# Half of tile B's convolution branch moved behind tile A's output projection in a two-layer hybrid decoder trunk

**Profile.** One profiled execution on the slowest core, in us unless ns is written; L12 is line 12 of the kernel. 1 busy time (PEld: TensorE's weight loads), 2 busy tenths in 40 slices (PEclk: granted clock), 3 DMA queues, 4 the chain that ended last, 5 costly groups with the idle time before them and its releaser, 6 DMA issues.

```text
span 2589.6 us, 43270 instructions; the slowest of 8 cores (2580.4 to 2589.6 us)
## 1 busy us (share of the span) xinstructions
PE 2390.7 (92%) x15888; PEld 1408.0 (54%) x15888; DVE 903.7 (35%) x1729; ACT 1049.1 (41%) x1984; POOL 246.8 (10%) x471
## 2 busy tenths in 40 slices
PE   1999899899999799989999989988998999999997
PEld 0655455565667454546555545645454565555564
DVE  1155431225531216551033543022554305254412
ACT  2543442354252355263264344235425416442521
POOL 1111010111111010001010000000000100100000
PEclk9999999999999899999999999989999999999999
DMA  8888565879767794337465355566443645744542
GB/s 173 128 135 133 88 98 89 140 117 155 128 101 117 166 160 72 66 66 131 73 101 96 66 95 94 88 143 130 80 92 66 115 82 86 123 76 82 96 80 77
DMA packets 77451, 272.30 MB, mean 105 GB/s; under 512 B 9344, under 2 KB 11648, under 8 KB 77056
## 3 DMA queue, kind: packets, MB, share of 16 engines
q0 software_dynamic: 67248, 244.38, 56.9%
q1 hardware_dynamic: 10000, 25.14, 3.3%
HBM read 504.12 MB, written 13.65 MB: 200 GB/s over the span
## 4 chain that ended last, share of the span: by engine, by line
PE 80%; DVE 6%; issue 5%; DMA 5%; ACT 4%; SPq 0%; DVEq 0%; POOL 0%; ACTq 0%; POOLq 0%
PE pall L533 80%; DMA bigB<-bias 1%; DVE bigB L972 1%; DMA xA<-xin 1%; ACT sqB L854 1%; DVE bigA L972 1%; DVE regB L972 1%; DMA wslot<-w_ff 1%; DVE rD L972 1%; ACT regB L917 1%; DVE tmp L972 1%; DMA xB<-xin 1%; DMA wslot<-w_ada 1%; DVE regA L972 0%; ACT pall L889 0%
## 5 line engine op out<-in xcount | busy, mean ns | idle before, releaser
L533 PE MATMUL pall<-regB,wslot 128*128 128x384 bf16 x3888 | 670.0, 326 | 20.6 <-DVE rD L972 11.7
L533 PE MATMUL pall<-regA,wslot 128*128 128x384 bf16 (+4 forms) x3888 | 643.2, 319 | 14.7 <-DVE rD L972 6.6
L533 PEld LDWEIGHTS pall<-regB,wslot 128*128 128x128 bf16 x3888 | 375.6, 98 | 278.4 <-issue 39.9
L533 PEld LDWEIGHTS pall<-regA,wslot 128*128 128x128 bf16 x3888 | 372.9, 98 | 245.7 <-issue 37.8
L533 PE MATMUL pall<-bigB,wslot 128*128 128x384 bf16 (+1 forms) x2752 | 469.3, 325 | 2.5 <-DVE bigB L972 2.5
L533 PE MATMUL pall<-bigA,wslot 128*128 128x384 bf16 (+1 forms) x2688 | 438.9, 318 | 8.6 <-DMA wslot<-w_ff 5.5
L533 PEld LDWEIGHTS pall<-bigB,wslot 128*128 128x128 bf16 (+1 forms) x2752 | 262.9, 98 | 175.5 <-issue 11.8
L533 PEld LDWEIGHTS pall<-bigA,wslot 128*128 128x128 bf16 x2688 | 262.0, 98 | 162.0 <-issue 14.4
L854 ACT ACTIVATE sqA<-pall 128x384 bf16<-128x384 f32 (+1 forms) x96 | 45.5, 474 | 424.7 <-PE pall L533 424.6
L1273 POOL DMA_DIRECT2D wslot<-w_ff x192 | 101.3, 529 | 942.2 <-PE pall L533 942.2
L841 ACT ACTIVATE bigB<-pall 128x384 bf16<-128x384 f32 x192 | 94.3, 491 | 153.4 <-PE pall L533 153.4
(11 more groups left out here) (117 smaller groups left out, 1709.9 us busy)
## 6 DMA issues: line engine op xcount, KB each, us to landing
wslot<-w_ff POOLq DMA_DIRECT2D x192, 512.0 KB, 6.8
wslot<-w_in POOLq DMA_DIRECT2D x150, 512.0 KB, 8.2
wslot<-w_ada POOLq DMA_DIRECT2D x48, 512.0 KB, 10.3
wslot<-w_brc POOLq DMA_DIRECT2D x24, 512.0 KB, 6.3
wslot<-w_bra POOLq DMA_DIRECT2D x24, 512.0 KB, 6.1
wslot<-w_o POOLq DMA_DIRECT2D x24, 512.0 KB, 7.4
xA<-xin SPq DMA_DIRECT2D x12, 384.0 KB, 15.6
xB<-xin SPq DMA_DIRECT2D x12, 384.0 KB, 7.0
```

The costliest lines, as they stand in the source:

```text
L533: return e.matmul(out, lhsT=lhsT, rhs=rhs, start=start, stop=stop, **kw)
```

**Timings so far.**

- time, median of 3 runs (lowest, highest): 2627.28 us (2592.95, 2881.11)
- profiled execution, its own time: 2591.1 us
- its span on the slowest core (all 8: 2580.4 to 2589.6): 2589.6 us
- TensorE matmul busy: 2390.7 us (92%), 15888 matmuls
- VectorE busy: 903.7 us (35%)
- ScalarE busy: 1049.1 us (41%)
- chain that ended last: TensorE, VectorE, issue, DMA, ScalarE: 80%, 6%, 5%, 5%, 4%
- mean granted TensorE clock, share of full speed: 0.990 to 0.993
- moved by DMA: 272.30 MB, mean 105 GB/s

**Computes.**

```python
# per layer (2 layers), tokens x 1024 features
h = rms_norm(x, g_pre1) * (1 + sc1) + sh1
b_g, c_g, xc, q, k, v, gates = split(h @ w_in)
y_conv = (b_g * short_conv(c_g * xc)) @ w_br_conv          # "brc"
y_attn = window_attention(q, k, v, ...) @ w_br_attn        # "bra"
g_conv, g_attn = split(sigmoid(gates))
mixed = (g_conv * y_conv + g_attn * y_attn) @ w_o          # "wo"
x = x + ga1 * rms_norm(mixed, g_post1)
h2 = rms_norm(x, g_pre2) * (1 + sc2) + sh2
ff = square(relu(h2 @ w_ff1)) @ w_ff2                      # "ff1", "ff2"
x = x + ga2 * rms_norm(ff, g_post2)
```

**Modification.** The first four of tile B's eight convolution-branch projections stay ahead of tile A's attention branch and output projection. The last four come behind them, at the head of the list of B's attention branch and output projection, through which the 13 fills of tile A are spread; that list now has 20 projections where it had 16.

```diff
             S += weave(dense, att, marks[:len(att)])
-            S += eight("brc", B)
+            S += eight("brc", B)[:4]
             S += with_ssq(eight("bra", A) + eight("wo", A), "post1")
-            units = eight("bra", B) + eight("wo", B)
+            units = eight("brc", B)[4:] + eight("bra", B) + eight("wo", B)
             fa = post_fills(A, l, "post1", 1, (A, l, "pre2"))
             S += with_ssq(weave(units, fa, spread(len(units), len(fa))), "post1")
```

**Effect.** Change in run time: -0.77%.

| | before | after |
|---|---|---|
| time, median (lowest) | 2594.82 us (2592.95), 5 runs | 2573.83 us (2572.63), 5 runs |
| ratio to before, 95% interval | 1 | 0.9923 [0.9904, 0.9943] |
| profiled execution, its span | 2591.1, 2589.6 us | 2573.6, 2572.1 us |
| TensorE matmul busy | 2390.7 us | 2386.9 us |

The kernel is 0.77% faster, 20 us of 2594 us, beyond the interval.

What follows compares the result with a forecast made beforehand. TensorE's in-order instruction list, busy 92% of the span, bounds the kernel. Savings of 1.1 + 0.7 + 0.5 = 2.3 us a stretch, six times 14 us, from 2591.1 us gave a forecast of 2579 us, range 2560 to 2620 us.

Steps and rivals of the forecast that it cites:

- two kinds of waits: TensorE's standstills per stretch: sums of A's residual squares arriving early, 2.1 us; B's output-projection sums waiting for ScalarE, 4.2 us.
- nothing would be added: In the moved projections: no new wait, since the later half of the convolution branch has its inputs long before.
- three terms: Savings per stretch: 1.1 us on A's squares, 0.7 us on B's output projections, 0.5 us of pipelining; 2.3 us together.
- the waits for the residual's squares: At the sums of A's squares: the first pair's wait nearly goes, 1.0 us of 2.1 us is kept, 1.1 us saved.
- four extra gatings of 0.56 us: On VectorE, from the moved projections: they use up part of the gain from spacing A's pieces.
- one stop fewer in the output projection: In B's output projection: five, not six, of eight projections are followed by a piece of A, 0.7 us less.
- lost overlap: At each removed TensorE stop: about 0.2 us of pipelining saved, 0.5 us a stretch.
- The other side: Feed-forward weight loads: slots free about 20 us later, each stretch pays a 6.8 us landing, 2618 us; slower by over 2%: 0.04.

**Why the prediction was right.**

**What the gain is.** The measured outcome, 20 us less, comes from spreading tile A's 13 pieces of normalisation over 20 projections instead of 16, so that TensorE, which works its list in order, reaches a sum of squares later than its operand is ready. In the six stretches between A's output projection and A's feed-forward 19.3 us were gained, and 1.8 us lost outside them. With the projections moved and the pieces left where they had been, the kernel took 2593.04 us against 2593.26 us of the kernel before (ratio 1.0001 [0.9989, 1.0013]): the move itself is worth nothing.

**The mechanism.** The prediction said that TensorE's order bounds the kernel in this stretch, that two kinds of waits would shrink (2.1 us per pass for the squares of A's residual, 4.2 us for the squares of B's output projections), and that nothing would be added. The waits shrank as said: 2.1 us became 0.7 us in the pass looked at and about 0.4 us or less in the others, and 4.2 us became 3.3 us. Almost nothing was added, 0.1 to 0.2 us of waiting for B's last merge in five of the six passes. The Trainium skill, "TensorE: Matmul & The Clock Gate", section "Step-by-step: what each phase is for", says that only weight loads are pulled ahead and that the matmuls themselves stay in program order. By that rule a sum that waits holds up the projections behind it, and the trace agrees: in the kernel before nothing of TensorE's runs in the 1.42 us ahead of the first sums.

**The size.** It forecast 14 us, and 20 us came; 2573.83 us lies in its range of 2560 to 2620 us. All three terms were too small. For a pass with the most frequent pattern (from A's output projection to A's feed-forward 43.23 us before, 45.13 us after with 5.20 us of moved projections in it, so 3.30 us gained):

- the waits for the residual's squares were to give back 1.1 us, and gave 1.79 us (1.42 + 0.36 + 0.36 to 0.16 + 0.19). This is the step that missed most. It charged VectorE four extra gatings of 0.56 us, but two of them, back to back, took 1.01 us together, and the merge that had stood ahead of the first residual was no longer there, so the residual began 0.65 us earlier, counted from the start of the same run of projections;
- one stop fewer in the output projection was to give 0.7 us, and gave 0.89 us (4.22 to 3.33 us): one more stop shrank from 0.73 to 0.57 us;
- lost overlap was put at 0.5 us and is what remains, 3.30 - 1.79 - 0.89 + 0.10 = 0.72 us; the 0.10 us is the wait for B's last merge, which grew from 0.40 to 0.50 us. Two stops fewer, at 0.16 us each, make 0.32 us of it. The other 0.40 us is inside the pairs of sums of A's squares, which the prediction didn't count: the four pairs took 2.85 us before and 2.46 us after, since two of them now find their squares ready.

With the projections moved and only the residual's pieces respaced, the kernel took 0.9948 of the time before [0.9932, 0.9965]; with the projections moved and only the one stop in the output projection removed, the stretch shortened by 1.07 us, though the time, ratio 0.9994 [0.9959, 1.0028], couldn't show it. In the pass measured for both, 1.90 + 1.07 = 2.97 us, against the 2.95 us that the whole change gave there.

**Two readings.** The forecast of 2579 us is 14 us below the lowest time, 2592.95 us, and not below the 2591.1 us that it names; from there it would be 2577 us. And the part of the list that it speaks of, B's two projections, lasts 32.7 us (1517.09 to 1549.76 us before); 39 us was the width of the window in which the waits were read, which ends in A's feed-forward. Neither changes the terms.

**Overlap.** A projection's eight matmuls take 1.30 us in a run, 163 ns each. In the kernel after, a projection with its sum of squares takes 1.46 us from start to start where nothing waits, and 2.35 us where the sum waits 0.73 us. So such a stop costs 0.89 us, its idle time and 0.16 us more, where the prediction had about 0.2 us more. The Trainium skill, in the same page's section "Single matmul latency", gives (398 + N)/2.4 ns for one matmul with N columns at full clock; an estimate by that page for 384 columns is 326 ns, 163 ns more than one matmul of a run. The trace has 326 ns and 0.16 us too, but as no independent check: the ends of matmuls are modelled in the profile, and what is measured is the 0.89 us from start to start.

**The other side.** The prediction feared that the feed-forward weights, whose slots come free later, would crowd. The landing time rose from 6.8 to 7.3 us, but TensorE waited 5.4 us for them in all, against 5.5 us before, and never in the six stretches: they had room.

**What it left unsaid.** The move is still needed. When the pieces were respaced in the old order, with nothing moved, the kernel took 2605.23 us (ratio 1.0051): 1.6 us less wait for the squares, 1.9 us more for the last merge, which VectorE could only do after the last residual. At most 1 us of that loss is the waits. The rest is the clock: the six stretches took 12.5 us longer than before, and the granted clock fell in five of them to its lower level, 1.2 GHz, around the end of the stop for the last merge, which had grown from 0.4 to 2.3 us. In the one stretch in which it didn't fall, the time was 43.39 us against 43.23 us before. Moving more than four projections wasn't tried: the slots of the first two weight slices of that branch are refilled with the last two slices of the output projection, which A's own output projection needs before the moved projections would have run.

**What to carry to other kernels.**

Where work of one tile is woven into another's in a fixed order, look at each wait of the engine that bounds the kernel and ask whether the instruction could stand one unit later; here that was worth about as much again as the change (2573.83 to 2550.67 us, by keeping each sum of squares of B's output projection behind the next projection). Independent matmuls can be placed where a long chain through the other engines runs, above all those that ask little of the engine that the chain needs. Here moving them without spreading the chain's pieces over them gave nothing, and spreading the pieces without them shifted the wait to the next thing that the same engine owed. Look at the longest single stop and not only at the sum of the waits: the sum stayed about the same there, but one stop of 2.3 us went with a fall of TensorE's clock that cost more than all that the waits changed.

**What the runs showed of the hardware that was not expected.**

The kernel with respaced pieces and nothing moved ran with a granted TensorE clock of 0.982 to 0.988 on all cores, where the others' profiled executions had 0.989 to 0.994, and TensorE's busy time was 2404.5 us against 2381.7 to 2390.7 us in all the other kernels. Between A's output projection and A's feed-forward its waits in a pass add up to nearly the same (6.9 against 6.8 us without the one for A's last merge), but 2.3 us of them are one stop, where the longest was 1.4 us before. Around the end of that stop the clock fell from 2.4 to 1.2 GHz in 42 of 48 passes (six on each of 8 cores), and stayed at full level in all these stretches of every other kernel. At the lower level eight matmuls took 2.77 us instead of 1.46 us from the first start to the last end, and the six stretches of the slowest core took 12.5 us longer than before.
